# A two-layer hybrid trunk on one core: modulation weights loaded two blocks later in the queue, the SSM input products spread over four places, and some preparation steps moved

## The edit

Six things differ.

1. `plan_loads`: the mod items that PE uses at block i stand ahead of the weights of block i + 2.
2. `ssm_in` of layer 0, 256 products at t = 12, becomes four parts of 64 at t = 9, 10, 11 and 12; layer 1 keeps them together at t = 6. It no longer waits for `kf`, since `taps_round` of layer 0 now uses bank `b_y`.
3. The rounds of layer 0 stand at t = 2, 4, 6, 7, 8 (two each) instead of 2, 4, 5, 6, 7.
4. For layer 1, DVE's `b_source` stands behind `lo` of its block instead of ahead, its second one a block later (block 39), and ACT's two `b_spread` in blocks 38 and 40 instead of 37 and 38.
5. ACT's half of layer 1's `table` stands half a block later (t = 91), behind `hi` and a round's copy; DVE's stays.
6. Start: DVE makes `h` ahead of `lo(0)`, ACT does all eight `norm_hi` ahead of `hi(1)`, and block 0 on PE goes hi x hi (waits for `hi` alone), then hi x lo, then lo x hi.

```diff
--- before.py
+++ after.py
@@ -135,6 +135,7 @@
 
 Z_AT = (12, 6)
 SSM_AT = [{z + 1: 0, z + 4: 1} for z in Z_AT]
+SSM_IN_AT = [{Z_AT[0] - 3 + k: (k,) for k in range(4)}, {Z_AT[1]: range(4)}]
 SSM_OUT_AT = [{z + 5: 0, z + 9: 1} for z in Z_AT]
 SSM_Y_AT = [z + 10 for z in Z_AT]
 SSM_SPLIT_AT = [z + 11 for z in Z_AT]
@@ -164,11 +165,11 @@
 NEXT_MOD_AT = {PREP_AT + 2 + 4 * n: (0, NORM_MODS + n) for n in range(DK - NORM_MODS)}
 
 ROUNDS = 2 * STEPS + 2
-B_AT = [{}, {PREP_AT + 2: (0,), PREP_AT + 3: (1,)}]
-ROUND_AT = [{2: (0, 1)} | {4 + n: (2 * n + 2, 2 * n + 3) for n in range(STEPS)}, {2 * (PREP_AT + 4 + n) + 1: (n,) for n in range(ROUNDS)}]
+B_AT = [{}, {PREP_AT + 2: (0,), PREP_AT + 4: (1,)}]
+ROUND_AT = [{2: (0, 1), 4: (2, 3), 6: (4, 5), 7: (6, 7), 8: (8, 9)}, {2 * (PREP_AT + 4 + n) + 1: (n,) for n in range(ROUNDS)}]
 TABLE_AT = [None, 2 * (PREP_AT + 10)]
 POWERS_AT = [[7, 9], [2 * (PREP_AT + 15), 2 * (PREP_AT + 17)]]
-B_SPREAD_AT = [{0: 0, 1: 1}, {PREP_AT + 2: 0, PREP_AT + 3: 1}]
+B_SPREAD_AT = [{0: 0, 1: 1}, {PREP_AT + 3: 0, PREP_AT + 5: 1}]
 C_SPREAD_AT = [{3: 0, 4: 1}, {PREP_AT + 15: 0, PREP_AT + 17: 1}]
 TAPS_AT = [11, 2 * (PREP_AT + 19)]
 DECAY_AT = [12, 2 * (PREP_AT + 20)]
@@ -210,11 +211,10 @@
 
     items = [("mod", 0, 0, k) for k in range(DK)]
     items.append(("main", 0, 0))
-    for l in range(DEPTH):
-        for i in range(NB):
-            items += [("mod", *m) for m in mods_at(l, i)]
-            if (l, i) != (0, 0):
-                items.append(("main", l, i))
+    for mi in range(1, DEPTH * NB):
+        if mi >= AHEAD:
+            items += [("mod", *m) for m in mods_at(*divmod(mi - AHEAD, NB))]
+        items.append(("main", *divmod(mi, NB)))
     count, slot_of, landed, after = [0] * N_RAW, {}, {}, {}
     owner = [None] * N_RAW
     for n, item in enumerate(items):
@@ -644,13 +644,12 @@
                     last = nc.tensor.transpose((b_s, b_t)[g % 2][:, k * P:(k + 1) * P], mix[:, t, (4 * n + k) * P:(4 * n + k + 1) * P], ident[:, :])
                 last.then_inc(mixt_ready, 1)
 
-            def ssm_in(l):
-
-                pe.wait_ge(u_ready, 2 * l + 2)
-                pe.wait_ge(bc_cp, ROUNDS * (l + 1))
-                if l == 0:
-                    pe.wait_ge(kf_ready, 1)
-                for k in range(CT):
+            def ssm_in(l, parts):
+
+                if parts[0] == 0:
+                    pe.wait_ge(u_ready, 2 * l + 2)
+                    pe.wait_ge(bc_cp, ROUNDS * (l + 1))
+                for k in parts:
                     for a in range(2):
                         for j in range(STEPS):
                             for q in range(4):
@@ -658,7 +657,8 @@
                                 o = b_z[q][:, (2 * k + a) * NC:(2 * k + a + 1) * NC]
                                 last = mm(o, bl[r, a, STEPS - 1 - j, k, :], u_ssm[r, k, j * NC:(j + 1) * NC],
                                           start=(k == 0 and a == 0 and j == 0), stop=(j == STEPS - 1), skip_group_check=True)
-                last.then_inc(z_ready, 1)
+                if parts[-1] == CT - 1:
+                    last.then_inc(z_ready, 1)
 
             def ssm_within(l):
 
@@ -701,7 +701,7 @@
             def v_transposes(l):
 
                 if l == 0:
-                    pe.wait_ge(tap_cp, 1)
+                    pe.wait_ge(kf_ready, 1)
                 for c, t0 in enumerate((0, CHUNK, P)):
                     last = nc.tensor.transpose(b_y[:, c * P:(c + 1) * P], vT[:, t0:t0 + P], ident[:, :])
                 last.then_inc(vt_ready, 1)
@@ -786,7 +786,9 @@
 
                 pe.wait_ge(ca_ready, 2 * (l + 1))
                 pe.wait_ge(bc_cp, ROUNDS * (l + 1))
-                o = round_bank(l, 0)
+                if l == 0:
+                    pe.wait_ge(tap_cp, 1)
+                o = b_y
                 for k in range(CT):
                     for a in range(2):
                         for q in range(4):
@@ -803,7 +805,10 @@
                 mi = l * NB + i
                 W, V = whi[mi % N_HI], wlo[mi % N_LO]
 
-                pe.wait_ge(s_lo[lo_engine(i)], LO_NO[(l, i)] + 1)
+                if mi:
+                    pe.wait_ge(s_lo[lo_engine(i)], LO_NO[(l, i)] + 1)
+                else:
+                    pe.wait_ge(s_hi, 1)
                 w8 = [w[:, :].rearrange("p (k n) -> p k n", k=DK) for w in (W, V)]
                 w4 = [w[:, :].rearrange("p (k n) -> p k n", k=4) for w in (W, V)]
                 if n == 0 and kind in ("su", "fg"):
@@ -813,9 +818,14 @@
                     for k in range(DK):
                         pe.wait_ge(hhi_ready, h0 + k + 1)
                         for c in range(2):
-                            for w in w8:
+                            for w in (w8 if mi else w8[:1]):
                                 mm(o[:, c * T:(c + 1) * T], w[:, k, c * P:(c + 1) * P], hhi[:, k, :], start=(k == 0 and c == 0 and w is w8[0]), stop=False,
                                    skip_group_check=True)
+                    if mi == 0:
+                        pe.wait_ge(s_lo[lo_engine(0)], LO_NO[(0, 0)] + 1)
+                        for k in range(DK):
+                            for c in range(2):
+                                mm(o[:, c * T:(c + 1) * T], w8[1][:, k, c * P:(c + 1) * P], hhi[:, k, :], start=False, stop=False, skip_group_check=True)
                     for k in range(DK):
                         pe.wait_ge(hlo_ready, h0 + k + 1)
                         for c in range(2):
@@ -917,8 +927,8 @@
                         prep_round(l, n)
                 if l == 0 and t == TAPS_AT[0]:
                     taps_round(l)
-                if t == Z_AT[l]:
-                    ssm_in(l)
+                if t in SSM_IN_AT[l]:
+                    ssm_in(l, SSM_IN_AT[l][t])
                 if t in SSM_OUT_AT[l]:
                     if SSM_OUT_AT[l][t] == 0:
                         ssm_within(l)
@@ -1123,7 +1133,7 @@
                 act.wait_ge(kt_ready, l + 1)
                 for q in range(4):
                     r = slice(32 * q, 32 * q + 32)
-                    last = fn(kf[r, :, :, r], round_bank(l, 0)[r, :].rearrange("p (c t o) -> p c t o", c=CT, t=STEPS), ACT.Copy)
+                    last = fn(kf[r, :, :, r], b_y[r, :].rearrange("p (c t o) -> p c t o", c=CT, t=STEPS), ACT.Copy)
                 last.then_inc(kf_ready, 1)
 
             def table(l):
@@ -1271,7 +1281,7 @@
                 if l + 1 < DEPTH and t in ROUND_AT[l + 1]:
                     for n in ROUND_AT[l + 1][t]:
                         round_copy(l + 1, n)
-                if l + 1 < DEPTH and t == TABLE_AT[l + 1]:
+                if l + 1 < DEPTH and t == TABLE_AT[l + 1] + 1:
                     table(l + 1)
                 if l + 1 < DEPTH and t == TAPS_AT[l + 1]:
                     taps_copy(l + 1)
@@ -1291,9 +1301,8 @@
             table(0)
             rinv_copy(0)
             hi(0)
-            norm_hi(0, 0, 4)
+            norm_hi(0, 0, DK)
             hi(1)
-            norm_hi(0, 4, DK)
             for l in range(DEPTH):
                 for i in range(NB):
                     side(l, 2 * i)
@@ -1543,6 +1552,8 @@
                 for k in range(DK):
                     V.scalar_tensor_tensor(out=h[:, k, :], in0=turned_x(n, k), scalar=s[:, k:k + 1], in1=rinv_rows[:, :],
                                            op0=ALU.mult, op1=ALU.mult).then_inc(h_full, 1)
+                if n == 0:
+                    lo(0)
                 for k in range(DK):
                     dve.wait_ge(hhi_ready, h0 + k + 1)
                     V.scalar_tensor_tensor(out=hlo[:, k, :], in0=h[:, k, :], scalar=modv[:, shift + k:shift + k + 1],
@@ -1831,7 +1842,6 @@
             b_factor(0)
             mod_bias(0)
             mod_vectors(0, 0)
-            lo(0)
             norm(0, "su", 0, scale1, M_SH1)
             lo(1)
             b_source(0, 0)
@@ -1861,15 +1871,14 @@
                             discretize(l + 1)
                         if i == PREP_AT + 1:
                             b_factor(l + 1)
-                        if i in B_AT[l + 1]:
-                            b_source(l + 1, B_AT[l + 1][i][0])
-
                     if l + 1 < DEPTH and NAMES[i] == ("wo", 2):
                         spread_ldt(l + 1)
                     if i < NB - 1 and NAMES[i] != ("wo", 3):
                         lo(l * NB + i + AHEAD)
                     if (l, i) == (0, 0):
                         b_source(0, 1)
+                    if l + 1 < DEPTH and i in B_AT[l + 1]:
+                        b_source(l + 1, B_AT[l + 1][i][0])
                     if NAMES[i] == ("wo", 3):
                         root(2 * l + 1, 0)
                     post(l, i, (1,) if NAMES[i][0] in EARLY else (0, 1))
```

## The computation

```python
mod = (c_act @ w_mod[l] + b_mod[l])[:, None, :]            # 1024 x 6144 weights
sh1, sc1, g1, sh2, sc2, g2 = jnp.split(mod, 6, axis=-1)
h = rmsnorm(x, norm1_g[l]) * (1.0 + sc1) + sh1
proj = h @ w_in[l]                                         # 1024 x 5376
q, k, v, ca, cb, su, gates = jnp.split(proj, ...)
y_attn = sliding_window_attention(q, k, v, sinks) @ w_attn_o[l]
y_conv = conformer_conv(ca, cb, ...)                       # 31 taps, layer norm, silu, conv_pw
y_ssm  = s5_ssm(su, ...)                                   # complex diagonal scan, two GLU products
mixed = gate_a * y_attn + gate_c * y_conv + gate_s * y_ssm
x = x + g1 * (mixed @ w_out[l])
h2 = rmsnorm(x, norm2_g[l]) * (1.0 + sc2) + sh2
x = x + g2 * ((silu(f_gate) * f_up) @ w_ffn_out[l])        # f_gate, f_up = split(h2 @ w_ffn_in[l])
```

## Baseline

| | us |
|---|---|
| runs of the kernel | 1000.43, 1006.67, 1006.22; median 1006.22 |
| profiled execution: time | 1004.95 |
| profiled execution: span | 1003.1 |
| profiled execution: mean granted TensorE clock | 0.966 of full |
| PE / DVE / ACT busy | 933.7 / 668.5 / 463.1 |
| DMA queue of the weights | 195.03 MB, 58.0% of 16 engines' span |

### Its profile

One profiled execution on the slowest core, in us unless ns is written; L12 is line 12 of the kernel. 1 busy time (PEld: TensorE's weight loads), 2 busy tenths in 40 slices (PEclk: granted clock), 3 DMA queues, 4 the chain that ended last, 5 costly groups with the idle time before them and its releaser, 6 DMA issues.

```text
span 1003.1 us, 16044 instructions
## 1 busy us (share of the span) xinstructions
PE 933.7 (93%) x6823; PEld 787.3 (78%) x6823; DVE 668.5 (67%) x913; ACT 463.1 (46%) x540; POOL 9.3 (1%) x11
## 2 busy tenths in 40 slices
PE   5789999989999999999997998998999899999995
PEld 1688876766767889889996997766676699999994
DVE  4773978999477674365456676899966755454545
ACT  4674135623646463545345333573264454343432
POOL 2000000000000000000000000000000000000000
PEclk9798999999999999999998999999999999999998
DMA  8955235648767545566757335454867655555521
GB/s 358 243 192 211 85 128 210 228 150 294 274 242 232 179 155 200 191 232 210 242 178 177 119 127 208 161 216 131 270 249 263 224 181 176 191 188 179 200 85 42
DMA packets 128630, 196.13 MB, mean 196 GB/s; under 512 B 30793, under 2 KB 90705, under 8 KB 122415
## 3 DMA queue, kind: packets, MB, share of 16 engines
q1 hardware_dynamic: 128247, 195.03, 58.0%
q10 hardware_dynamic: 312, 0.08, 0.0%
HBM read 194.02 MB, written 1.06 MB: 194 GB/s over the span
## 4 chain that ended last, share of the span: by engine, by line
PE 57%; DVE 25%; ACT 6%; DMA 6%; issue 3%; SPq 1%; ACTq 0%; DVEq 0%
PE bank L568 16%; PE bank L569 15%; PE bank L570 15%; DVE wlo L1368 9%; DVE yc L1651 6%; ACT whi L1034 3%; PE bank L604 2%; PE bank L659 2%; DMA raw<-in_w_out 2%; PE bank L817 1%; PE bank L682 1%; DMA raw<-in_w_in 1%; DMA raw<-in_w_mod 1%; PE bank L670 1%; PE bank L782 1%
## 5 line engine op out<-in xcount | busy, mean ns | idle before, releaser
L1368 DVE TENSOR_TENSOR wlo<-raw,whi 128x2048 fp32r<-128x2048 f32 (+1 forms) x135 | 302.7, 2243 | 232.0 <-PE bank L570 182.0
L1034 ACT ACTIVATE whi<-raw 128x2048 fp32r<-128x2048 f32 x132 | 252.3, 1912 | 172.2 <-DMA raw<-in_w_in 85.5
L568 PE MATMUL bank<-hhi,whi 128*128 128x256 f32 x928 | 267.8, 289 | 2.5 <-DVE wlo L1368 2.5
L569 PE MATMUL bank<-hlo,whi 128*128 128x256 f32 x928 | 264.5, 285 | 0.0
L570 PE MATMUL bank<-hhi,wlo 128*128 128x256 f32 x928 | 264.5, 285 | 0.0
L568 PEld LDWEIGHTS bank<-hhi,whi 128*128 128x128 f32 x928 | 180.1, 194 | 9.8 <-issue 5.0
L569 PEld LDWEIGHTS bank<-hlo,whi 128*128 128x128 f32 x928 | 180.1, 194 | 0.6
L570 PEld LDWEIGHTS bank<-hhi,wlo 128*128 128x128 f32 x928 | 180.0, 194 | 0.0
L568 PE MATMUL bank<-whi,bhi 128*128 128x512 f32 x304 | 122.5, 403 | 3.3 <-DVE wlo L1368 3.3
L569 PE MATMUL bank<-wlo,bhi 128*128 128x512 f32 x304 | 119.9, 394 | 0.0
L570 PE MATMUL bank<-whi,blo 128*128 128x512 f32 x304 | 119.7, 394 | 0.0
(11 more groups left out here) (254 smaller groups left out, 887.5 us busy)
## 6 DMA issues: line engine op xcount, KB each, us to landing
raw<-in_w_mod SPq DMA_DIRECT2D x48, 1024.0 KB, 7.3
raw<-in_w_ffn_in SPq DMA_DIRECT2D x44, 1024.0 KB, 5.2
raw<-in_w_in SPq DMA_DIRECT2D x38, 1024.0 KB, 5.3
raw<-in_w_ffn_out SPq DMA_DIRECT2D x22, 1024.0 KB, 5.0
raw<-in_w_out SPq DMA_DIRECT2D x8, 1024.0 KB, 6.3
raw<-in_w_in SPq DMA_DIRECT2D x16, 256.0 KB, 4.8
raw<-in_ssm_glu_b SPq DMA_DIRECT2D x4, 1024.0 KB, 5.2
raw<-in_ssm_glu_a SPq DMA_DIRECT2D x4, 1024.0 KB, 5.1
```

The costliest lines, as they stand in the source:

```text
L568: mm(o, w_hi, a_hi, start=start, stop=False, skip_group_check=True)
L569: mm(o, w_hi, a_lo, start=False, stop=False, skip_group_check=True)
L1034: fn(whi[mi % N_HI][:, :], raw[SLOT[item]][:, :], ACT.Copy).then_inc(s_hi, 1)
L1368: part = V.tensor_tensor(wlo[mi % N_LO][:, n], raw[SLOT[("main", *divmod(mi, NB))]][:, n], whi[mi % N_HI][:, n].bitcast(F32), ALU.subtract)
```

## A guess before measuring

It took TensorE's products as the bound (busy 933.7 of 1003.1 us). Early parts 5.4, loads 5.5, B's source 3.4 and table 3.8 sum to 18.1: 986.9 from 1004.95, taken as 988; range 980 to 999.

## Timing with the edit

Faster: a run takes 1.2% less time than it did.

The changed kernel takes **992.2 us** (median of 991.05, 992.01, 992.44 and 994.33); beside it the kernel before took 1004.9 (median of four, 1000.43 to 1006.67). The ratio is 0.9883, with a 95% interval of 0.9844 to 0.9921; measured again on another chip (e5) it is 0.9880 (0.9855 to 0.9905; one run of the kernel before took 2298 us beside it and is left out). So the change gains 12 us. The forecast was 988 in a range of 980 to 999: the time fell within it, but the terms that made the sum did not come out as written, and this part is mostly about that.

A forecast was written before the change was run, and what follows sets the result against it.

The forecast's parts named there:

- the early parts: Start, layer 0's rounds and split `ssm_in`, up to 117 us: 5.4 us gained after new waits and low clock.
- Start (6): Start of the run, blocks 0 and 1: reordered work gains 0.4 us, bounds 0 and 0.6.
- Rounds (3): Layer 0's rounds: the 2.13 us wait for a copy at 57.45 goes, plus 1.7 for the clock; 3.8 gained.
- The new wait at t = 9: `ssm_in` at t = 9 waits for copies of rounds 8 and 9 behind ACT's spread; 1.4 us lost.
- `ssm_in` in four (2): Layer 0: parts of 64 between full-width products keep layer 1's pace; 4.4 plus 1.9 clock less 1.1 rotation: 5.2 us.
- Rotation: Layer 0, rotation at 117.00: TensorE waits 0.91 us now, some 2.0 after the change, taking back 1.1.
- New low clock: After waits at the start, t = 9 and the rotation: an even chance each of 1.7 us; 2.6 lost.
- Loads (1): Earlier weight loads end waits at both layers' mixes, layer 1's block 8 and two smaller places: 5.5 us gained.
- B's source (4): Block 39: `lo` ahead of `b_source` ends a wait, 1.7 us, plus 1.7 for the clock: 3.4 gained.
- the table (5): At 409.65 us: TensorE's 2.15 us wait for round 6's copy goes, plus 1.7 for the clock: 3.8 gained.
- DVE swallows it: Rival, 159 to 250 us: DVE, 98% busy, does not come earlier and 5.4 us are lost: 993; chance 0.14.
- Mod items late: Rival: mod items of blocks 14, 20, 22, 23 stop TensorE in two layers, 26 us lost: 1013; chance 0.06.

The follow-up runs named there:

- e2: The kernel before with the new order of loads, B's source and the table (parts 1, 4 and 5): 990.21 us, ratio 0.9862.
- e9: The kernel before with parts 2, 3 and 6 alone (`ssm_in` split, rounds moved, start turned round): 1000.45 us, ratio 0.9953.
- e3: The changed kernel with layer 0's `ssm_in` in one piece at t = 12 again: 987.84 us, ratio 0.9841.
- e1: The kernel before with part 1 alone, the new order of the list of loads: 993.27 us, ratio 0.9899.
- e6: The changed kernel with the weight loads of blocks 8 and 9 held until layer 0's `ssm_in` is done: 990.43 us, ratio 0.9852.

## Afterwards

### Why the prediction was right and wrong

The total was right by luck, since errors of both signs met: loads 10.1 us instead of 5.5, B and table 3.1 to 3.7 instead of 7.2, and the early parts -2 instead of +5.4 (990.21 for e2, 992.2 to 992.3 with them). 10.1 + 3.7 - 2 is 11.8, in this order of adding; alone on the kernel before, the early parts gain 4.7 (e9). Point by point:

- **Start (6), 0.4.** TensorE starts 2.6 us earlier and block 2 starts 0.02 (after), 0.7 (e5) and 0.4 us (e3) earlier; what lies between is lost in waits for round copies at 50 to 52 us (0.4 and 0.7 in the changed kernel, 2.1 and 0.7 in e3). Right.
- **Rounds (3), 3.8.** Right: the wait at 57.45 is gone, and from block 2 to block 4 the changed kernel gains 4.0 us. The 1.7 us of it for the clock are what came in the trace of the kernel before: e1 and e2 have the same wait (2.12), followed by a low clock in e1 and by none in e2.
- **The new wait at t = 9, 1.4.** Right: 1.33 (1.35 in e5), for the cause named, ACT's spread ahead of the copies.
- **`ssm_in` in four (2), 5.2.** This is the step that failed. I read the stand of 1.28 us and the second 98 products at 59 ns as the price of short products in one row, and layer 1's 7.37 us as what the split would reach. But layer 1 is in one piece too, and the first 158 products of layer 0 run at 30 ns in a row (4.69 us), both in the same rows, which should have stopped me: the split was not what differed. The 59 ns are the low clock behind the stand. e1 gets rid of the loss with one piece and other loads; the split then cost 4.4 us (e3). The mechanism, a packet of the program behind weights, shows in the DMA queues of the kernel before, of which the prediction has no row.
- **Rotation, 2.0 us of wait.** 1.62 in the changed kernel and 1.56 to 1.62 in all twelve runs. Right within 0.4; the prediction's own terms, 17.4 less 15.8, give 1.6.
- **New low clock, even chances.** Right for one of the three waits: after that at t = 9 (1.31 to 1.35 us) the changed kernel has 6.8 us of low clock in one execution and none in the other, and e9 has 6.8 and e6 none, two of four. After the wait at the rotation none of the fourteen traces has a low clock. e5, the wait in the timeline of TensorE:

```profile
70.07 2.01 PE L658 MATMUL bank<-u_ssm,blx 32*128 32x64 f32 x64 [1.35 <-ACT blx L1100]
```

  and the stretch behind it:

```profile
70.00:76.00 6.00, 5.93 (x96) 4.99 (x96) 3.43 (x4) 2.68 (x4) 0.00 (x0) 1.00 0.49 165
```

  The size was off: 6.8 us at half clock costs 3.4, not 1.7 (block 5 starts 3.6 us later in that execution than in e5's). The rule of the Trainium skill that I had weighed ("TensorE: Matmul & The Clock Gate", "What's actually happening") says that the low clock is the default and activity releases it. That each of these waits would then cost a stretch was my inference; the traces contradict it, at t = 9 in e5 and at every rotation. What the same section calls run-variable is how many matmuls run at the low clock at a kernel's start; it does not say it of a fall behind a short wait, but these executions differ there too.
- **Loads (1), 5.5.** The waits named came out near what was said: between blocks 27 and 29 the changed kernel gains 1.2 (2.2 wanted) and in layer 1 0.8 (1.6 wanted), each short by the new wait of block 28; at layer 1's scores 2.6 (1.0 wanted) in the changed kernel and 1.0 in e1, the rest being a low clock that came in one and not in the other. Missed was that the order of the loads also decides when TensorE's program arrives: 5.3 us by block 8 in e1.
- **B's source (4), 3.4, and the table (5), 3.8.** In the trace 3.5 and 3.9; over many runs 3.1 to 3.7 together. Two things are wrong in the sum: it lacks the new wait of 1.14 us (1.3 by the starts of the blocks), which I had looked for in `lo` (covers of 1.0 and 1.5 us) while it came at a copy of C behind `bhi`; and it takes the low clock behind block 39 as certain, which of the four traces with that wait only the kernel before has. Without that clock and with the wait, 7.2 becomes 4.2.
- **DVE swallows it.** Out. From block 13 to 18 the gain is kept (0.8 to 1.1, 8.1 to 8.4 in e3); only e9 loses 1.0 us there, with 6.8 us of low clock from 174.2 where the kernel before has 3.4. DVE's stretch did not start 6 us earlier in the changed kernel, as my list asked, since TensorE itself did not.
- **Mod items late.** The mechanism exists, but at block 28, which I had not named, for 2.2 us instead of 26. The four places that I had called tight were fine since the items land in 5.2 us, less than the 5.7 at which I let it decide. What made block 28 late is what stands ahead of it on SP: one microsecond of issuing two rows, and the 512 KB that one of them moves. The prediction had the queue's waits in mind. The Trainium skill's "DMA: Bandwidth & Descriptors", "Anatomy of one DMA", says that a semaphore wait happens on the issuing sequencer before dispatch; the trace agrees, since it is SP that stands, 201.8 us in 31 places, ahead of mod items. But the delay at block 28 is not such a wait.
- **SP's waits for mod use**, 360.6 us, are no longer among its large waits; mod items now wait for DVE's `lo` instead, and hardly anything behind them is late.
- **The range.** The gain of 13.6 us for its upper case gives 991.4 from the profiled 1004.95, not 993 as the prediction has it. The measured 992.2 lies just above it, and inside the stated 980 to 999.

### What to carry to other kernels

A stand that ends with "issue" is not the price of the instructions around it until the instruction queue has been looked at: where many short instructions stand together, see whether a packet of the program comes late behind weights, and move either the loads or the short work. Before a slow piece of code is booked as what an edit will mend, compare the piece with its twin elsewhere in the same trace, and ask what really differs. And a low clock seen behind a wait in one execution is worth its chance, not its length.

### What the runs showed of the hardware

TensorE's program comes in packets of 256 instructions through the DMA engines, shared with the weights (54 packets of 16 KB, inferred to be TensorE's from their count and order). Around `ssm_in` of layer 0 a packet started 1.1 to 1.3 us after TensorE entered the 256 ahead of it when the engines were free by then, and 2.3 to 4.2 us after when weights filled them for longer; the whole from there to the next instruction was 3.6 to 6.6 us. These are figures of this place: over a whole trace, mostly wide products, packets start from 6.6 us ahead of the place in the program to 4.4 us behind it.

Short products (30 ns each with their weight load) use 256 instructions in 3.2 to 3.9 us. So a stretch of over 256 of them had next to no cover even with free engines (0.52 us of stand in e6, none in e3), and under weights a stand of 0.9 to 3.4 us came in five of the six traces in which the 256 were mostly short products; in the sixth, e9 with 0.37 us, the traffic ended 1.1 us in. 128 wide products, 0.12 us from start to start, last 15 us, and no stand of this kind was seen among them.
